# Decode outputs of an HGRN mixer: two-column products on four column groups, put into the batch of a head's outputs and taken out once per pair of heads

**Trace summary.** One profiled execution on the slowest core, in us unless ns is written; L12 is line 12 of the kernel. 1 busy time (PEld: TensorE's weight loads), 2 busy tenths in 40 slices (PEclk: granted clock), 3 DMA queues, 4 the chain that ended last, 5 costly groups with the idle time before them and its releaser, 6 DMA issues.

```text
span 2039.7 us, 35913 instructions
## 1 busy us (share of the span) xinstructions
PE 2000.0 (98%) x14826; PEld 1763.5 (86%) x14826; DVE 1284.8 (63%) x2214; ACT 742.8 (36%) x1432; POOL 314.5 (15%) x405
## 2 busy tenths in 40 slices
PE   8999999999989999999999999999999999999998
PEld 8997777769769999999999986898888888888896
DVE  3127777656642566766422327768888888888867
ACT  3127878754422454545211112132222322222323
POOL 0012000001320222321000000011132211121206
PEclk9999999999999999999999999999999999999999
DMA  9423010227662222323112213121111211111112
GB/s 221 128 68 130 12 43 12 94 106 259 221 229 52 59 59 49 74 49 106 42 32 63 73 51 116 32 83 42 44 50 48 67 42 42 45 50 49 55 42 84
DMA packets 140750, 159.21 MB, mean 78 GB/s; under 512 B 25842, under 2 KB 122443, under 8 KB 135724
## 3 DMA queue, kind: packets, MB, share of 16 engines
q1 hardware_dynamic: 132556, 114.14, 18.6%
q0 software_dynamic: 8032, 42.78, 6.7%
HBM read 141.32 MB, written 19.76 MB: 79 GB/s over the span
## 4 chain that ended last, share of the span: by engine, by line
PE 88%; DVE 6%; ACT 2%; SPq 1%; issue 1%; DMA 1%; POOL 0%; DVEq 0%; ACTq 0%; POOLq 0%
PE PS L1025 52%; PE PS L1801 12%; PE PS L1279 4%; PE PS L1367 3%; PE PS L1259 3%; PE PS L1696 2%; PE PS L1225 1%; PE PS L1352 1%; DVE arena L3021 1%; PE PS L1227 1%; PE PS L1605 1%; PE PS L1787 1%; PE PS L1288 1%; SPq L897 1%; PE PS L1480 1%
## 5 line engine op out<-in xcount | busy, mean ns | idle before, releaser
L1025 PE MATMUL PS<-x_low,w_high_mlp 128*128 128x344 f32 x1056 | 337.7, 320 | 0.0
L3021 DVE TENSOR_TENSOR arena<-arena,PS 128x512 f32<-128x512 f32 x336 | 225.1, 687 | 96.4 <-PE PS L1801 89.6
L1025 PE MATMUL PS<-x_high,w_low 128*128 128x344 f32 x768 | 246.0, 320 | 0.0
L1025 PE MATMUL PS<-x_high,w_high_mlp 128*128 128x344 f32 x720 | 231.3, 321 | 0.0
L1025 PEld LDWEIGHTS PS<-x_low,w_high_mlp 128*128 128x128 f32 x1056 | 198.3, 188 | 3.1
L1025 PE MATMUL PS<-x_low,w_high_hgrn 128*128 128x344 f32 x600 | 191.9, 320 | 0.0
L2169 ACT ACTIVATE aT<-PS 128x344 f32<-128x344 f32 x90 | 41.0, 456 | 373.2 <-PE PS L1025 314.3
L1801 PE MATMUL PS<-w_down_parts_high,hidden_parts_high 128*128 128x512 f32 x392 | 155.8, 397 | 1.1
L1801 PE MATMUL PS<-w_down_parts_high,hidden_parts_low 128*128 128x512 f32 x392 | 154.3, 394 | 0.0
L1025 PE MATMUL PS<-x_high_a,w_low 128*128 128x344 f32 x480 | 153.4, 320 | 0.0
L1025 PE MATMUL PS<-x_high_b,w_low 128*128 128x344 f32 x468 | 149.6, 320 | 0.0
(11 more groups left out here) (495 smaller groups left out, 4934.2 us busy)
## 6 DMA issues: line engine op xcount, KB each, us to landing
wring<-in_w_in SPq DMA_DIRECT2D x100, 256.0 KB, 3.4
wring<-in_w_up SPq DMA_DIRECT2D x64, 256.0 KB, 3.2
arena<-in_w_down SPq DMA_DIRECT2D x16, 1024.0 KB, 4.9
arena<-in_x_prompt SPq DMA_DIRECT2D x16, 512.0 KB, 3.9
x_high_kept<-x_high_att SPq DMA_DIRECT2D x1, 4128.0 KB, 14.4
arena<-in_w_out SPq DMA_DIRECT2D x2, 2048.0 KB, 8.5
out<-in_cache_win_kv SPq DMA_DIRECT2D x1, 4088.0 KB
out<-arena SPq DMA_DIRECT2D x7, 512.0 KB
```

Source lines behind the costliest of these rows:

```text
L1025: mm = pe.matmul(out, w, x, start=(start and k == 0 and i == 0), stop=(stop and k == tiles - 1 and i == 2))
L3021: ins = dve.tensor_tensor(y, y, sums, ALU.subtract if m == 4 else ALU.add)
```

**Timings so far.**

- median of 3 runs: 2046.31 us (2040.78 to 2050.05)
- the profiled execution's own time: 2041.56 us
- its span, first to last instruction: 2039.7 us
- TensorE products busy: 2000.0 us (98%)
- TensorE weight loads busy: 1763.5 us (86%)
- VectorE busy: 1284.8 us (63%)
- ScalarE busy: 742.8 us (36%)
- GpSimd busy: 314.5 us (15%)
- mean granted TensorE clock: 0.997

**Reference program.**

```python
def hgrn_recurrent(q, k, v, log_f, s0):
    def step(s, inp):
        qt, kt, vt, lft = inp
        s = jnp.exp(lft)[..., None] * s + kt[..., None] * vt[..., None, :]
        return s, jnp.einsum('bhk,bhkv->bhv', qt, s)
...
    o = o * lax.rsqrt(jnp.mean(jnp.square(o), axis=-1, keepdims=True) + LN_EPS) * norm_g.astype(f32)
    o = o.reshape(b, t, I_B) * jax.nn.silu(gb.astype(f32))
```

**Change tried.** The products become 128 x 2 and are spread over four groups of 32 columns: sequence b goes to group b % 4, row b // 4, so that two products add up in each group. `first` picks the two columns of `qz` of which one holds the query. They now stand inside the batch of the head's own outputs, behind `out_states`. VectorE takes them out in `decode_pair`, once for two heads, with four copies of 2 rows each into a target of 128 partitions, `vspread`, which is set to zero once; it lies where `vdec` lay. TensorE waits for a pair's copies (`dg_dve`) before the query unit of heads 2, 4 and 6. At the end, four products with a rearranged identity take the place of the four transposes, and squares, sums, roots and factors run on 128 partitions.

```diff
+            vspread = view(o, 512); o += 512
...
-        def decode_out(h, n=1):
-            at, row = T // 3 + DV * (h % 2), 32 * (h // 2)
-            return PS[row:row + NB, 0, at:at + DV * n]
+        def decode_out(group, h, n=1):
+            at = T // 3 + DV * (h % 2)
+            return PS[32 * group:32 * group + 2, 0, at:at + DV * n]
...
                 for b in range(NB):
-                    mm = pe.matmul(decode_out(h), qz[:, h, b, :], sth[:, b, :], start=(b == 0), stop=(b == NB - 1),
+                    first = b - b // 4
+                    mm = pe.matmul(decode_out(b % 4, h), qz[:, h, b, first:first + 2], sth[:, b, :], start=(b < 4), stop=(b >= 4),
                                    skip_group_check=True)
...
                             for t in range(NQ):
                                 out_states(h, t)
+                            pe.wait_ge(u_act, 3 * n + 1)
+                            state_out(h)
...
+                if h >= 2 and h % 2 == 0:
+                    pe.wait_ge(dg_dve, h // 2)
                 if h + 1 < HG:
                     unit_matmuls(pe, unit_q(h + 1))
                 if h and h % 2 == 0:
                     turn_out(h - 1)
-                if h + 1 < HG:
-                    pe.wait_ge(u_act, 3 * unit_q(h + 1) + 1)
-                    state_out(h)
...
             for j in range(4):
-                mm = pe.transpose(PS[:, 2, 480 + NB * j:480 + NB * (j + 1)], vdec[:, P * j:P * (j + 1)], ident[0:NB, 0:NB])
+                mm = pe.matmul(PS[:, 2, 480 + NB * j:480 + NB * (j + 1)], vspread[:, P * j:P * (j + 1)],
+                               ident.rearrange("p (a r) -> p r a", a=4)[:, 0:2, :], start=True, stop=True)
...
+            def decode_pair(p):
+                if p == 0:
+                    dve.wait_ge(vd_out, 16)
+                    hv(dve.memset(vspread, 0.0))
+                dve.wait_ge(dg_ps, 2 * p + 2)
+                for j in range(4):
+                    ins = dve.tensor_copy(vspread[32 * j:32 * j + 2, 2 * DV * p:2 * DV * (p + 1)], decode_out(j, 2 * p, 2))
+                dv(ins)
...
                 if h and h % 2 == 0:
+                    decode_pair(h // 2 - 1)
                     out_squares(h - 1)
...
-            dve.wait_ge(dg_ps, HG)
-            for h in range(0, HG, 2):
-                dv(dve.tensor_copy(vdec[:, DV * h:DV * (h + 2)], decode_out(h, 2)))
...
+            decode_pair(HG // 2 - 1)
+            by_head = vspread.rearrange("p (h v) -> p h v", h=HG)
+            dv(dve.tensor_tensor(sqb, by_head, by_head, ALU.mult))
+            dv(dve.tensor_reduce(hsm[:, 24:32], sqb, AX.X, ALU.add))
```

More of the change, by code:

```diff
@@ L567, in hybrid_step @@
         o = X_B + 4 * T
-        vdec = view(o, 512, rows=NB); o += 512
+        vdec = view(o, 512, rows=NB)
+        vspread = view(o, 512); o += 512
         gbd = view(o, 4, NB); o += 4 * NB
@@ L2092, in _ @@
             act.wait_ge(dg_dve, 6)
-            act.activation(hsm[0:NB, 32:40], hsm[0:NB, 24:32], ACT.Sqrt, scale=1.0 / DV, bias=hsm[0:NB, 95:96]).then_inc(r_act, 1)
+            act.activation(hsm[:, 32:40], hsm[:, 24:32], ACT.Sqrt, scale=1.0 / DV, bias=hsm[:, 95:96]).then_inc(r_act, 1)
             rms_factors(HG - 1)
@@ L2734, in out_normed @@
                 dve.wait_ge(on_s, h + 1)
+            dv = Steps(dve, dg_dve)
+            def decode_pair(p):
[6 more added lines that the diff above has]
+                dv(ins)
             prepare(0)
@@ L2772, in _ @@
                     out_squares(h)
-            dv = Steps(dve, dg_dve)
-            dve.wait_ge(dg_ps, HG)
-            for h in range(0, HG, 2):
-                dv(dve.tensor_copy(vdec[:, DV * h:DV * (h + 2)], decode_out(h, 2)))
-            dv(dve.tensor_tensor(sqb[0:NB], vdec.rearrange("p (h v) -> p h v", h=HG), vdec.rearrange("p (h v) -> p h v", h=HG),
-                                 ALU.mult))
-            dv(dve.tensor_reduce(hsm[0:NB, 24:32], sqb[0:NB], AX.X, ALU.add))
+            decode_pair(HG // 2 - 1)
+            by_head = vspread.rearrange("p (h v) -> p h v", h=HG)
+            dv(dve.tensor_tensor(sqb, by_head, by_head, ALU.mult))
+            dv(dve.tensor_reduce(hsm[:, 24:32], sqb, AX.X, ALU.add))
             out_squares(HG - 1)
             dve.wait_ge(r_act, HG)
-            dv(dve.reciprocal(hsm[0:NB, 40:48], hsm[0:NB, 32:40]))
-            dv(dve.tensor_tensor(vdec.rearrange("p (h v) -> p h v", h=HG), vdec.rearrange("p (h v) -> p h v", h=HG),
-                                 hsm[0:NB, 40:48].unsqueeze(2).to_broadcast([NB, HG, DV]), ALU.mult))
+            dv(dve.reciprocal(hsm[:, 40:48], hsm[:, 32:40]))
+            dv(dve.tensor_tensor(by_head, by_head, hsm[:, 40:48].unsqueeze(2).to_broadcast([P, HG, DV]), ALU.mult))
             out_normed(HG - 1, HG + 1)
```

**Estimate beforehand.** TensorE was taken to bound nearly all of the chain, with VectorE on it into heads 2, 4 and 6. Terms -3.7 - 0.7 + 3.0 + 0.5 + 0.2 = -0.7 us gave 2045.6 us, range 2040 to 2050.

**After the run.** The kernel needs nearly the same time, 0.21% more.

The changed kernel takes 2048.68 us (median of 22 runs, 2046.77 to 2056.61), the kernel before 2043.88 in 22 runs beside them (2038.67 to 2051.15). The ratio is 1.0021, interval 1.0011 to 1.0031: **slower by about 4.3 us** (2.2 to 6.3; the medians lie 4.8 apart), where 0.7 us less had been forecast. The median lies inside the stated 2040 to 2050 only because that range was made wide enough for the spread of single runs; the direction is wrong.

What follows compares the result with a forecast made beforehand.

Steps and rivals of the forecast that it cites:

- New products: Behind the batch of a head's outputs: sixteen records take 0.26 us if the four column groups overlap, 0.99 if not.
- copies: VectorE, ahead of the squares in heads 2, 4 and 6: four copies 0.32 us apart, 1.25 us, 1.27 with the wait.
- squares: VectorE, heads 2, 4 and 6: 0.69 us for 0.97 because GpSimd's steps come later, 0.28 us back each.
- memset: VectorE, head 2: setting the copies' target to zero once takes 0.49 us, +0.5 us with its wait.
- no wait of the copies on TensorE: Before the query unit of heads 2, 4 and 6: TensorE's new wait for the copies costs 0.
- odd heads' products worth nothing on TensorE's side: Heads 1, 3 and 5: 0.92 us leaves TensorE but not the chain, so worth 0.
- head 7's products: Between two gates in the merge, in four groups: 0.26 us for 0.99, -0.7 us.
- The stretch into an even head: From query unit's end to outer products, heads 2, 4 and 6: longer by 0.99 us per pair, +3.0 together.
- the end's eight products: At the end, four products of two records each replace four transposes: +0.2 us.
- Even heads, four times: 0.92: Even heads' TensorE stretches: removed products save 1.18 us, added cost 0.26; four times, -3.7 us.
- VectorE and ScalarE lie beside it: From an even head to the next odd one: the chain is TensorE alone, so its saved time counts fully.
- the third rival: Heads 2, 4 and 6: TensorE's clock falls behind longer waits, 1.7 us lost three times, net +4.4, 2050.7 us; chance 0.07.

Runs made afterwards that it cites:

- the filler's run: Changed kernel plus ten unused 128x128x344 products where TensorE waits in heads 2, 4 and 6; stage 307.25 us, ratio to the kernel before 1.0020.
- odd products back: Changed kernel with odd heads' products back after the query unit, in four groups; stage 309.33 us, ratio to the kernel before 1.0020.
- low part early: Changed kernel with VectorE's low part of the next forget unit ahead of its wait for ScalarE's exponentials in even heads; ratio to the kernel before 1.0012.
- memset early: Changed kernel with the memset of the copies' target one head earlier, in head 1; stage 309.68 us, ratio to the kernel before 1.0015.

**Why the prediction was wrong.**

**Right, with their sizes.** New products 0.27 us for 0.26; copies 1.18 for 1.25, 0.30 apart; squares 0.70; memset 0.50; no wait of the copies on TensorE (VectorE goes from the low part to the copies without idle time); odd heads' products worth nothing on TensorE's side; head 7's products 0.99 to 0.34, with no wait for GpSimd, whose steps end at 952.33 us when TensorE comes to them at 953.85. The stretch into an even head was longer by 0.95 where 0.99 was worked out, by 1.39 in head 2 where 1.49 was. The page TensorE: Matmul & The Clock Gate of the Trainium skill (section "Wait — 56ns, not 53.3ns?") gave an estimated 0.40 us for the products; 16 records in 0.27 are 17 ns each, so the measurement decides for the row. **Off in size:** the end's eight products take 0.79 us on the chain where four transposes took 0.34, +0.45 for +0.2.

**First step that failed: "Even heads, four times: 0.92".** The step rested on "VectorE and ScalarE lie beside it". They did, but VectorE only with 1.2 us to spare in head 4: its low part ended 28.06 us after the outer products' start and TensorE wanted it after 29.2. I had asked whether GpSimd would be late for TensorE in head 7, and not whom GpSimd disturbs if it comes later. Moving odd heads' products moved its steps into the recurrence; VectorE lost 0.85 us in the recurrence and the copy ahead of it, and the 0.3 us of slack that was left is less than the 0.97 saved. Without falls, the four even stretches gave 0.8 us together (the filler's run) for 3.7 forecast: 2.9 us of the miss. About 2.5 of it lie in heads 2, 4 and 6, where odd products back regains them (its two falls taken off). The other 0.5 lie in head 0 and are not GpSimd's doing: the recurrence takes 9.91 us there too, but VectorE had only 0.9 us to spare, and the low part early regains them. The rows to read were VectorE's own timeline in an even stretch and the time to the low part.

**Second step: the third rival was put aside.** Its mechanism came true: the clock fell behind the longer waits. The argument against it was one stretch of the earlier trace rows, 1.52 us busy of 4 with the clock at 1.00. That was one stretch without a fall, taken as if it were a bound. Head 2 of the changed kernel was busier, 1.88 us of 4, and the clock fell: such a row shows that a fall need not follow, not that it can't. The rival's price of 1.7 us was also about right: 1.5 us on TensorE's rows for a short fall, 3.0 for a long one. Two long falls cost the stage 2.28 and 2.15 us against the filler's run (44.42 - 42.14, 33.09 - 30.94), less than 3.0 because TensorE would otherwise have waited for VectorE (in head 2 it stops for 0.48 us with the filler, and not at all behind the fall). That is 4.4 of the stage's 6.7 us. The rival's net of +4.4 is near the measured +4.3 by luck: it had three falls of 1.7 us, where two of about 2.2 came, and nothing of the 2.9 us lost to VectorE. But it had a chance of 0.07 and deserved far more, since the sum itself stated that TensorE would idle 1.9 to 2.4 us longer.

Against a forecast of -0.7, then: +2.9 from VectorE, +4.4 from the clock, +0.2 at the end and -0.2 on the copies give +6.6 of the stage's 6.7. The whole time shows +4.3 in its interval of 2.2 to 6.3, less than the stage of the profiled execution. Where the difference lies is not shown: the timed runs have no stage on record. Nor does the whole time show the clock's share by itself, since the filler's ratio (1.0020) is that of the change (1.0021); this split rests on the stages.

**Still open:** why head 4 has no fall in the changed kernel while heads 2 and 6 have one, when its idle time is that of head 6 (5.91 us busy of the 8 ahead of the outer products in both). With the memset early all three heads have the same 5.92 us busy of 8, and again heads 2 and 6 fall and head 4 does not. With odd products back, heads 2 and 4 fell and head 6 did not. So the idle time of those 8 us does not decide alone; no run here settles what else does.

**What to carry to other kernels.**

Before work is put on the path of an engine that feeds TensorE, count TensorE's idle time in that stretch as a cost of its own: here 1.2 us of copies cost 1.0 by themselves and, where the clock fell, 1.5 to 3 us more on TensorE's rows. When a step moves, ask not only who waits for it but what it will now run beside. And look for the gap in which small work is free: the same copies cost nothing inside VectorE's wait for the exponentials.

**What was not expected of the hardware.**

A 0.30 us instruction of VectorE took up to 0.98 while GpSimd ran beside it, though neither waits for the other by a semaphore. And in the changed kernel's heads the granted clock fell although no single wait of TensorE was longer than 2.29 us: that was head 2's, ahead of L1609, with units and inner products before it. The page TensorE: Matmul & The Clock Gate of the Trainium skill (Part 1) has it that the lower level is the default and activity lifts it; the filler's run agrees, since products without any use kept the clock at 1.00.
